# A convolution's output kept by tokens, normalised on TensorE by diagonal matmuls

## What was changed

- The convolution swaps its operands: u is the stationary operand and the taps move, so its result has 128 tokens on partitions and 128 channels of 16 classes of tokens in the row. VectorE adds the bias and writes it to `c_tok`; nothing of it goes to DRAM. u gets two columns of zeros ahead (`uph` is 130 wide).
- Mean and variance come from `bn_stats` (three parts of each of 16 rows) and `bn_aggr` on VectorE, not from matmuls.
- Normalising is part of the turn back to channels on partitions: `turn0` multiplies each 128x128 block by a diagonal matrix of the inverse root (as bf16 high and low part) and adds the mean's rows with a matrix of ones.
- silu(z) of 20 tiles, not 4, is worked out ahead and kept in `szt` (partly in `hT`).
- Layer 0's gate is multiplied into the output weights by GpSimd, in 16 pieces loaded as float32; the output tiles are then added to x straight from PSUM.
- The channels of a block are in another order, and the weights are permuted on the host to match. The order of `later` and of the banks is changed.

```diff
-Z_AHEAD, OUT_LAG, TURN_LAG = 6, 9, 22
+Z_PRE, Z_ROOT, Z_ROW = 20, 14, 17
+OUT_LAG, TURN_LAG = 10, 23
...
-LATER_Z = {n: k for k, n in enumerate((1, 3, 5, 7, 8, 10, 11, 13, 14, 16, 17, 19))}
+LATER_A = {n: k for k, n in enumerate((26, 28, 34, 38))}
+LATER_Z = {n: k + 4 for k, n in enumerate((0, 1, 4, 5, 12, 13, 16, 17))}
...
-    cTb = ar.alloc([8, S], BF16)
+    c_tok = ar.alloc([16, D], BF16)
...
+    diag = ar.alloc([16, 2, 128], BF16)
+    rowm = ar.alloc([16, 128], BF16)
...
+    def szt(t4, cc):
+        return szt0[:, cc, :] if t4 == 0 else hT[:, cc, (t4 - 1) * 512:t4 * 512]
+    def gt(t4, cc):
+        return gt0[:, cc, :] if t4 == 0 else c_flat[:, (t4 - 1) * 4096 + cc * 512:(t4 - 1) * 4096 + cc * 512 + 512]
...
-                e.wait_ge(sem["c"], 4 * co + j + 1)
-                e.dma_start(out=c_d[co][:, 4 * j:4 * j + 4, :], in_=cph[:, 4 * j:4 * j + 4, :]).then_inc(c_out[j], 16)
...
-        e.wait_ge(sem["rstd_c"], 1)
-        e.wait_ge(sem["nmr"], 1)
-        for k in range(2):
-            e.dma_start(out=st_d[k].rearrange("(q i) -> q i", i=128), in_=st[0:128:8, 2 * k + 1, :]).then_inc(st_out, 16)
-        e.wait_ge(st_out, 32)
-        for r in range(4):
-            for k, S_ in ((0, S2), (1, S1)):
-                e.dma_start(out=S_[:, r * 512:(r + 1) * 512],
-                            in_=st_d[k:k + 1, r * 512:(r + 1) * 512].broadcast_to([128, 512])).then_inc(st_in[r], 16)
...
-                    mm = e.matmul(banks[b][:, o + shift:o + 128],
-                                  lhsT=tapm[m // 2 % 3][:, 3 * (g % 8) + shift, :, :].rearrange("p a c -> p (a c)"),
-                                  rhs=uph[cc % 2][:, g, 0:128 - shift], start=(shift == 0), stop=(shift == 2))
+                    mm = e.matmul(banks[b][:, o:o + 128], lhsT=uph[cc % 2][:, g, 2 - shift:130 - shift],
+                                  rhs=tapm[m // 2 % 3][:, 3 * (g % 8) + shift, :, :].rearrange("p a c -> p (a c)"),
+                                  start=(shift == 0), stop=(shift == 2))
             mm.then_inc(sem["conv_mm"], 1)
-        def conv_stats(m):
-            e.wait_ge(sem["c"], m + 1)
-            e.matmul(banks[6][:, :], lhsT=class_sum, rhs=cph[:, 4 * (m % 4):4 * (m % 4) + 4, :],
-                     start=(m == 0), stop=(m == 31)).then_inc(sem["s1_mm"], 1)
-            e.wait_ge(sem["csq"], m + 1)
-            e.matmul(banks[7][:, :], lhsT=class_sum, rhs=csq[m % 4][:, :],
-                     start=(m == 0), stop=(m == 31)).then_inc(sem["s2_mm"], 1)
+        def rows_turn():
+            e.wait_ge(sem["nmr_lo"], 1)
+            take(6, "nmrT", 1)
+            e.transpose(out=bankb[6][:, 0:128], in_=nhl[:, :], identity=ident).then_inc(sem["nmr_tr"], 1)
+        def turn0(n):
+            t4, cc = divmod(n, 8)
+            b = 6 + n % 2
+            if cc == 0:
+                e.wait_ge(sem["diag"], t4 + 1)
+            take(b, "sn", n + 1)
+            for k in range(4):
+                q, out = 4 * t4 + k, banks[b][:, 128 * k:128 * k + 128]
+                c_ = c_tok[:, q, 128 * cc:128 * cc + 128]
+                e.matmul(out, lhsT=c_, rhs=diag[:, q, 0, :], start=True, stop=False)
+                e.matmul(out, lhsT=c_, rhs=diag[:, q, 1, :], start=False, stop=False)
+                mm = e.matmul(out, lhsT=ones_b, rhs=rowm[:, q, :], start=False, stop=True)
+            mm.then_inc(sem["turn0_mm"], 1)
...
-        for n in range(32 + CONV_LAG + 1):
-            if n == CONV_LAG + 1:
-                take(6, "s1", 1)
-                take(7, "s2", 1)
+        for n in range(32 + CONV_LAG):
             if n < 32:
                 ag_tile(n)
-            elif n < 36:
+            else:
                 z_tile(n - 32)
             if 0 <= n - CONV_LAG < 32:
                 conv_tile(n - CONV_LAG)
-            if n - CONV_LAG - 1 >= 0:
-                conv_stats(n - CONV_LAG - 1)
-        for n in range(4, 8):
+            if n in LATER_A:
+                later(LATER_A[n], 6 + LATER_A[n] % 2)
+        for n in range(CONV_LAG, Z_PRE):
+            if n == Z_ROW:
+                rows_turn()
             z_tile(n)
         for n in range(TAIL):
+            if n < 32:
+                turn0(n)
+            if Z_PRE + n < 32:
+                z_tile(Z_PRE + n)
             if 0 <= n - OUT_LAG < 32:
                 out_tile0(n - OUT_LAG)
-            if 8 <= n + Z_AHEAD < 32:
-                z_tile(n + Z_AHEAD)
             if n in LATER_Z:
-                later(LATER_Z[n], 6 + LATER_Z[n] % 2)
+                later(LATER_Z[n], later_bank(n))
...
-        e.wait_ge(sem["var"], 1)
-        e.activation(out=st[:, 1, :], in_=st[:, 1, :], func=AF.Ln, bias=epsb[:, 0:1], scale=1.0).then_inc(sem["lnvar"], 1)
-        e.wait_ge(sem["lnvar"], 1)
-        e.activation(out=st[:, 1, :], in_=st[:, 1, :], func=AF.Exp, scale=-0.5).then_inc(sem["rstd_c"], 1)
-        rows_back(7)
-        for n in range(4):
+        for n in range(Z_PRE):
+            if n == Z_ROOT:
+                e.wait_ge(sem["var"], 1)
+                e.activation(out=lnv, in_=mv[:, :, 1], func=AF.Ln, bias=epsb[:, 0:1], scale=1.0).then_inc(sem["lnvar"], 1)
+                e.wait_ge(sem["lnvar"], 1)
+                e.activation(out=rc, in_=lnv, func=AF.Exp, scale=-0.5).then_inc(sem["rstd_c"], 1)
             silu_z(n)
         for n in range(TAIL):
             if n < 32:
                 silu_c(n)
-            if n >= 1 and n + 3 < 32:
-                silu_z(n + 3)
+            if Z_PRE + n < 32:
+                silu_z(Z_PRE + n)
...
+        def channel_stats(q, part):
+            first, last = ((0, 512), (512, 896), (896, 1024))[part]
+            e.bn_stats(out=bnst[:, q, 6 * part:6 * part + 6], in_=c_tok[:, q, first:last]).then_inc(sem["bn"], 1)
...
-                if m >= 4:
-                    e.wait_ge(sem["s1_mm"], m - 3)
-                    e.wait_ge(sem["csq"], m - 3)
-                    e.wait_ge(c_out[j], 16 * cc)
-                bias = vecs[:, V_CONVB + 16 * cc + 4 * j:V_CONVB + 16 * cc + 4 * j + 4]
-                e.tensor_tensor(out=cph[:, 4 * j:4 * j + 4, :], in0=banks[4 + m % 2][:, :].rearrange("p (g i) -> p g i", g=4),
-                                in1=bias[:, :, None].broadcast_to([128, 4, 128]), op=ALU.add).then_inc(sem["c"], 1)
+                if m == 0:
+                    e.wait_ge(sem["cbias_in"], 16)
+                e.tensor_tensor(out=c_tok[:, :, o:o + 32].rearrange("p q (k c) -> p k q c", k=4),
+                                in0=banks[4 + m % 2][:, :].rearrange("p (k q c) -> p k q c", k=4, q=16),
+                                in1=cbias[:, o:o + 32].rearrange("p (k c) -> p k c", k=4)[:, :, None, :].broadcast_to([128, 4, 16, 8]),
+                                op=ALU.add).then_inc(sem["c"], 1)
+                if 16 <= m:
+                    e.wait_ge(sem["c"], 16)
+                    channel_stats(m - 16, 0)
+                if 28 <= m:
+                    e.wait_ge(sem["c"], 28)
+                    for q in range(4 * (m - 28), 4 * (m - 28) + 4):
+                        channel_stats(q, 1)
+            if n in LATER_A:
+                later(LATER_A[n], 6 + LATER_A[n] % 2)
...
-        for k, b in ((0, 6), (1, 7)):
-            e.wait_ge(sem[("s1_mm", "s2_mm")[k]], 32)
-            if k == 0:
-                e.wait_ge(sem["conv_mm"], 32)
-            e.tensor_reduce(out=st[:, k, :], in_=banks[b][:, :].rearrange("p (s i) -> p i s", s=4),
-                            axis=mybir.AxisListType.X, op=ALU.add).then_inc(sem[("s1", "s2")[k]], 1)
-        e.wait_ge(sem["s1"], 1)
-        e.tensor_scalar(out=st[:, 0, :], in0=st[:, 0, :], scalar1=1.0 / D, scalar2=None, op0=ALU.mult).then_inc(sem["mu"], 1)
-        e.wait_ge(sem["mu"], 1)
-        e.tensor_tensor(out=st[:, 2, :], in0=st[:, 0, :], in1=st[:, 0, :], op=ALU.mult).then_inc(sem["mu2"], 1)
-        e.wait_ge(sem["mu2"], 1)
-        e.wait_ge(sem["s2"], 1)
-        e.scalar_tensor_tensor(out=st[:, 1, :], in0=st[:, 1, :], scalar=1.0 / D, in1=st[:, 2, :],
-                               op0=ALU.mult, op1=ALU.subtract).then_inc(sem["var"], 1)
...
+        e.wait_ge(sem["c"], 32)
+        for q in range(16):
+            channel_stats(q, 2)
+        e.wait_ge(sem["bn"], 48)
+        for q in range(16):
+            a = e.bn_aggr(out=mv[:, q, :], in_=bnst[:, q, :])
+        a.then_inc(sem["var"], 1)
         e.wait_ge(sem["rstd_c"], 1)
-        e.scalar_tensor_tensor(out=st[:, 3, :], in0=st[:, 0, :], scalar=-1.0, in1=st[:, 1, :],
-                               op0=ALU.mult, op1=ALU.mult).then_inc(sem["nmr"], 1)
-        def normalised(n):
-            t4, cc = divmod(n, 8)
-            cols = slice(t4 * 512, (t4 + 1) * 512)
-            if cc == 0:
-                e.wait_ge(st_in[t4], 32)
-            if n == 0:
-                e.wait_ge(sem["c_moved"], 128)
-            if n >= 1:
-                e.wait_ge(sem["cnm"], n)
-            e.tensor_tensor(out=t1[:, :], in0=cTb[:, cc, cols], in1=S2[:, cols], op=ALU.mult).then_inc(sem["cn"], 1)
```

(222 more changed lines are left out.)

14 lines of the change are left out of this document (3 added, 11 removed).

## The program it belongs to

```python
def conformer_conv_mixer(h, w_in, conv_w, conv_b, ln_g, ln_b, w_out):
    proj = h @ w_in
    val, glu_gate, z = jnp.split(proj, 3, axis=-1)
    u = val * jax.nn.sigmoid(glu_gate)
    u = lax.conv_general_dilated(
        u, conv_w[:, None, :], window_strides=(1,), padding=[(CONV_WIDTH - 1, 0)],
        dimension_numbers=("NWC", "WIO", "NWC"), feature_group_count=D_CONV) + conv_b
    u = jax.nn.silu(layer_norm(u, ln_g, ln_b))
    return (u * jax.nn.silu(z)) @ w_out

for layer in range(DEPTH):
    shift, scale, gate = ada_modulation(c, ada_w[layer], ada_b[layer])
    h = rms_norm(x, norm_g[layer]) * (1.0 + scale) + shift
    ...
    x = x + gate * y
```

## Where the time went without the edit

| | |
|---|---|
| time, median of 3 runs | 1226.42 us (1226.36 to 1226.5) |
| the profiled execution | 1222.93 us, span of its slowest core 1221.4 us |
| TensorE matmul (PE) busy | 1095.0 us, 90% |
| VectorE (DVE) busy | 852.1 us, 70% |
| ScalarE (ACT) busy | 761.0 us, 62% |
| GpSimd (POOL) busy | 259.7 us, 21% |
| output tile times gate, VectorE (L1098) | 0.685 us each |
| GpSimd product of 128x512 bf16 (L1391, layer 1) | 1.040 us each |

### One profiled run, no edit

One profiled execution on the slowest core, in us unless ns is written; L12 is line 12 of the kernel. 1 busy time (PEld: TensorE's weight loads), 2 busy tenths in 40 slices (PEclk: granted clock), 3 DMA queues, 4 the chain that ended last, 5 costly groups with the idle time before them and its releaser, 6 DMA issues.

```text
span 1221.4 us, 28592 instructions; the slowest of 8 cores (1212.7 to 1221.4 us)
## 1 busy us (share of the span) xinstructions
PE 1095.0 (90%) x9163; PEld 660.6 (54%) x9312; DVE 852.1 (70%) x1374; ACT 761.0 (62%) x1631; POOL 259.7 (21%) x288
## 2 busy tenths in 40 slices
PE   1289999579987899999999999999999999999898
PEld 1244555334433456666666666666666666666543
DVE  2445667538998657867867877776876876876786
ACT  4231222234565477887887887887888888888810
POOL 2303344211221421211121121111211211211100
PEclk9579999879988999999999999999999999999899
DMA  9926787786500731230330330330320320310523
GB/s 235 208 40 127 147 198 165 168 165 112 86 1 1 120 63 18 46 57 12 52 58 4 60 57 2 62 57 3 62 50 9 62 49 10 63 36 10 156 121 155
DMA packets 73070, 94.87 MB, mean 78 GB/s; under 512 B 37952, under 2 KB 46944, under 8 KB 72928
## 3 DMA queue, kind: packets, MB, share of 16 engines
q0 software_dynamic: 22032, 48.87, 25.0%
q1 hardware_dynamic: 34384, 39.98, 10.6%
q10 hardware_dynamic: 16512, 4.19, 1.6%
HBM read 121.42 MB, written 20.46 MB: 116 GB/s over the span
## 4 chain that ended last, share of the span: by engine, by line
PE 79%; issue 5%; ACT 5%; DMA 5%; DVE 4%; SPq 1%; POOL 1%; DVEq 0%; ACTq 0%; another core or an unknown queue 0%; POOLq 0%
PE bank L604 35%; PE bank L471 9%; PE bank L591 8%; PE bank L639 6%; PE bank L673 4%; PE bank L508 3%; DMA xs<-x 3%; PE bank L665 3%; PE bank L656 2%; PE bank L521 2%; PE bank L488 2%; ACT arena L885 1%; SPq L335 1%; POOL arena L1290 1%; ACT L885 1%
## 5 line engine op out<-in xcount | busy, mean ns | idle before, releaser
L604 PE MATMUL bank<-hT,arena 128*128 128x512 bf16 x2001 | 474.7, 379 | 3.1 <-ACT arena L837 0.5
L604 PEld LDWEIGHTS bank<-hT,arena 128*128 128x128 bf16 x2048 | 192.6, 98 | 186.6 <-issue 1.2
L885 ACT ACTIVATE arena<-bank,arena 128x256 bf16<-128x256 f32 (+1 forms) x768 | 276.9, 425 | 17.6 <-PE bank L639 16.3
L1150 DVE SCALAR_TENSOR_TENSOR arena<-bank,gq,arena 128x512 bf16<-128x512 f32 x192 | 208.5, 1127 | 85.1 <-ACT arena L840 83.9
L1391 POOL TENSOR_TENSOR arena<-arena 128x512 bf16<-128x512 bf16 x96 | 99.6, 1040 | 491.8 <-DVE arena L1174 485.0
L639 PE MATMUL bank<-arena 128*128 128x256 bf16 (+1 forms) x768 | 118.9, 250 | 19.0 <-ACT arena L860 12.1
L591 PE MATMUL bank<-arena,hT 128*128 128x128 bf16 x2048 | 124.7, 219 | 0.0
L591 PEld LDWEIGHTS bank<-arena,hT 128*128 128x128 bf16 x2048 | 119.9, 106 | 3.0 <-issue 2.0
L471 PE MATMUL bank<-hT,arena 128*128 128x512 bf16 x508 | 116.5, 385 | 5.1 <-DVE hT L986 3.4
L1202 DVE TENSOR_TENSOR arena<-arena 128x512 bf16<-128x512 bf16 x176 | 83.6, 475 | 50.7 <-ACT arena L885 49.8
L837 ACT ACTIVATE arena<-bank,epsb 128x512 f32<-128x512 f32 x96 | 66.2, 690 | 77.0 <-remote 48.1
(11 more groups left out here) (108 smaller groups left out, 1450.2 us busy)
## 6 DMA issues: line engine op xcount, KB each, us to landing
arena<-w POOLq DMA_DIRECT2D x80, 256.0 KB, 5.3
arena<-ada_w POOLq DMA_DIRECT2D x24, 512.0 KB, 8.0
xs<-x SPq DMA_DIRECT2D x16, 512.0 KB, 18.6
y<-xs SPq DMA_DIRECT2D x16, 512.0 KB, 2.6
arena<-w POOLq DMA_DIRECT2D x8, 512.0 KB, 9.9
conv_in<-arena SPq DMA_DIRECT2D x32, 128.0 KB, 5.0
arena<-conv_in SPq DMA_DIRECT2D x8, 512.0 KB, 5.0
conv_out<-arena SPq DMA_DIRECT2D x32, 128.0 KB, 5.2
```

Of the source, the lines that this page charges most:

```text
L604: mm = e.matmul(banks[b][:, :], lhsT=w[:, dc, :], rhs=hT[:, dc, r * 512:(r + 1) * 512], start=(dc == 0), stop=(dc == 7))
L885: x = e.activation(out=dst[:, off:off + ncol], in_=banks[4 + a % 2][:, off:off + ncol], func=AF.Exp, scale=rk)
L1150: a = e.scalar_tensor_tensor(out=dst.rearrange("p (j i) -> p j i", j=4), in0=banks[ITEM_BANK[it]][:, :].rearrange("p (i j) -> p j i", j=4) ...
```

## A guess before measuring

TensorE was taken to bound the kernel around this stage, but to idle or run at a lower clock within it. 49 - 7.7 - 17 = 24 us gained gave 1202 us, range 1192 to 1215.

## Measured

New time over old: 1.0029, so close to no change.

The change made the kernel slightly slower: 1229.88 us (median of 8 runs, lowest 1227.78) against 1226.39 us before. The ratio is 1.0029, 95% interval [1.0017, 1.0041].

A forecast was written before the change was run, and what follows sets the result against it.

The forecast's parts named there:

- 49 us of idle time and slow clock: Convolution's end to layer 1: 36.9 us of TensorE idle time in four stretches plus 12 us of lower clock can be had.
- Dropping the sums: Two sums per convolution tile go from TensorE, 0.43 us each, 13.8 us over 32.
- the turns by diagonals: Turning and normalising a tile takes TensorE 12 matmuls of 128 columns, 0.67 us; 32 tiles add 21.5 us.
- Twenty tiles of silu(z) ahead: After the convolution, eleven z tiles at about 1.8 us cover the new statistics chain, estimated at 15 us.
- VectorE no longer sets the pace at the end: From 340 us three of VectorE's five passes per tile leave: about 2.4 us per step against TensorE's 2.5.
- Its diagonals and statistics: Three diagonal batches and the bn_stats cost VectorE some 25 us, mostly under other work.
- Layer 1 is unchanged: Layer 1 stays as it was, so the 24 us gained before it are all on the path.
- 17 us of waits and slow clock: Tap matrices after 208 us, GpSimd normalisation and last evictions at the stage's end stay: 17 us left for them.
- 7.7 us of added work: TensorE's net extra work in this stage, after the sums go and the turns are added.
- The strongest way to slower: Folding weights takes 101 us unoverlapped, 238 to 339 us; kernel takes 1238 us. Half likelier with two buffers. Slower overall: 0.04.

## Looking back

### Why the prediction was wrong

The forecast was 1202 us, 24 us faster; the kernel took 1229.88 us, ratio 1.0029. The main cause: TensorE stood still twice, 14.3 and 27.5 us on the slowest core, for loads of modulation weights that GpSimd, which runs its list in order, could not issue, because they stood behind a late tap matrix and behind 16 products of the new folding. With those six loads put earlier in the list, and nothing else altered, the kernel took 1202.65 us (ratio 0.9841, interval 0.9791 to 0.9892), against 1.0029 with them where the change put them. Moving the first pair alone gave a ratio of 0.9943, the later four alone 0.9916.

- *49 us of idle time and slow clock can be had where TensorE always has work.* Right as a bound. With the first pair of loads early and the folding out (layer 0's gate left out of the computation) idle time from 208 to 396 us fell from 36.9 to 8.8 us, and the ratio was 0.9712, 35 us below the kernel before.
- *Dropping the sums saves 13.8 us of TensorE, the turns by diagonals add 21.5 us.* The turns are right in size: twelve matmuls of one take from 272.98 to 273.64 us, 0.66 us against the 0.67 assumed. The 13.8 us were read from the kernel before, whose sums are gone; no run puts them back alone.
- *Twenty tiles of silu(z) ahead cover a chain of statistics of about 15 us.* Right, though no row stood behind the 15 us. The last convolved tile is written from 249.97 us and the first mean rows stand at 263.49, 13.5 us later; TensorE works without a gap from 257.83 to the first turn at 267.38:

```profile
257.83 4.48 PE L532 MATMUL bank<-hT,arena 128*128 128x512 bf16 x20
262.14 0.22 PE L509 MATMUL bank<-cstb,arena 128*128 128x128 bf16 x1
262.20 5.34 PE L532 MATMUL bank<-hT,arena 128*128 128x512 bf16 x23
267.38 0.22 PE L521 MATMUL bank<-arena 128*128 128x128 bf16 x1
```

- *VectorE no longer sets the pace at the end: about 2.4 us per step for it, about 2.5 for TensorE.* Right in direction: 35.43 of 56 us busy from 340 us, where it was 49.13, and TensorE 55.58. In these 56 us VectorE added 23 output tiles, so a step took it 1.5 us and TensorE 2.4; VectorE had more room than forecast. Its diagonals and statistics, put at some 25 us, took 31.2 us (7.7 and 23.5).
- *Layer 1 is unchanged, so all of it is on the path.* Right: from its first matmul to the end the slowest core took 822.8 us before (1221.4 - 398.6) and 823.3 after (1228.1 - 404.8).
- *17 us of waits and slow clock stay.* This is the step that failed: 49 us stayed. From 208 to 396 us TensorE was idle for 44.6 us, where it had been for 36.9, and the lower clock cost it 4.5 us more (19.39 x 0.11 + 2.00 x 0.50 + 9.95 x 0.14, busy time by the clock's shortfall, from the short windows in the last section). With 49 us left of the 49 that could be had, and 7.7 us of added work, the sum makes the kernel 8 us slower; the spans of the slowest cores grew by 6.7 (1221.4 to 1228.1). That the two 49s agree is chance: there was more idle time and less slow clock.
- *Why those 17 us were wrong.* They were set aside for the waits that the kernel had before, tap matrices and the last evictions; the new order of GpSimd's list was not followed against TensorE's. Each `later` in TensorE's list is a wait for one load, so step 34 of the first stage needs the load of part 2 and step 4 of the last stage that of part 6, and both could be read in the changed kernel.
- *The strongest way to slower: folding takes 101 us if nothing overlaps and holds the first output tile; with two buffers about half is likelier, and it ends as that tile is due.* So the sum held nothing for it. The size with two buffers was right: from 254.88 to 300.34 us, 45.5 us. The place was wrong. Folding hurt not at the output tile, step 10 of the last stage, but six steps sooner, through a load that stood behind it. The output tile was the second line of the same cost: with the loads early it waited 8.5 to 12.6 us, so that folding did not end as that tile was due. Leaving folding out as well gave another 14 to 16 us.

Could the loads have left GpSimd's list? The Trainium skill, "DMA: Bandwidth & Descriptors", section "SWDGE vs HWDGE vs iDMA", states that a DMA which changes the type is issued from GpSimd alone. These loads turn float32 into bf16, and all of them were issued from GpSimd; no run here tried another engine, so none shows that rule; the runs show that another place in the same list is enough.

### What to carry to other kernels

When work is added to the list of an engine that also issues loads, follow each load behind it to the first wait for it, in the other engines' order: a load that nothing urgent needs still stops TensorE if its matmul stands in TensorE's list. Issue a load where its slot comes free, within a long loop if need be, and price the loop by its whole length (here 45.5 us for 20.7 us of products), not by the engine's share of busy time, which was only 23% over the kernel. Reckon the cost of the clock in windows short enough to tell work from idle time. When a restructuring measures as nothing, list what the bottleneck engine waited for before judging its parts: this one gained some 23 us once six loads were moved.

### What the runs showed of the hardware

A wait costs more than its length, by the clock after it. TensorE had worked at the full level (2.4 GHz, granted 1.00) until 280 us; through the second wait, of 27.5 us, the granted clock fell to 0.50, the lower level of 1.2 GHz; the first 2.00 us of work after it ran at that level, and the clock was 0.86 on average in the ten microseconds that followed. The windows of core 6 of the changed kernel (length, then PE, PEld, DVE, ACT, POOL; granted clock; DMA share; GB/s); the first follows the wait of 14.3 us:

```profile
230.00:250.00 20.00, 19.39 (x141) 11.75 (x145) 14.13 (x26) 3.58 (x6) 0.00 (x0) 0.89 0.12 20
270.00:280.00 10.00, 9.89 (x107) 6.28 (x106) 5.58 (x9) 5.50 (x8) 6.53 (x7) 1.00 0.27 86
290.00:300.00 10.00, 0.00 (x0) 0.00 (x0) 0.00 (x0) 0.00 (x0) 6.75 (x8) 0.50 0.29 96
300.00:310.00 10.00, 2.00 (x29) 1.97 (x31) 0.85 (x2) 0.20 (x1) 1.95 (x4) 0.50 0.65 106
310.00:320.00 10.00, 9.95 (x81) 5.53 (x82) 2.30 (x5) 4.71 (x7) 0.53 (x1) 0.86 0.64 107
```

By such windows the clock cost TensorE 4.5 us after its two long waits, and about 11 us before the change, where the idle time from 208 to 396 us was less (36.9 us against 44.6) but lay in many gaps between pieces of work. Whole stretches hide this: over them the same product gives 12 us for the changed kernel too (14.08 x 0.23 + 51.95 x 0.17), because it charges busy time with a clock that was low mostly while TensorE stood still. In two windows of core 0 before the change TensorE worked for 7.36 and 6.66 of 10 us, and the granted clock was 0.84 and 0.67 on average:

```profile
360.00:370.00 10.00, 7.36 (x31) 2.97 (x32) 9.69 (x15) 5.35 (x9) 2.71 (x2) 0.84 0.00 1
370.00:380.00 10.00, 6.66 (x30) 3.07 (x31) 8.69 (x14) 6.29 (x10) 0.00 (x0) 0.67 0.01 2
```

The matmuls of z and of the output tiles, the same before and after, show it: their mean length fell from 411 to 390 and from 396 to 379 ns. That is why TensorE's busy time fell although it had more matmuls. Two lines of the page before, then two of the page after (busy us, mean ns, idle us before):

```profile
L508 PE MATMUL bank<-hT,arena 128*128 128x512 bf16 x252 | 66.5, 411 | 18.3 <-ACT arena L799 18.0
L521 PE MATMUL bank<-arena 128*128 128x512 bf16 x245 | 62.0, 396 | 5.9 <-DVE arena L1098 5.2
```

```profile
L532 PE MATMUL bank<-hT,arena 128*128 128x512 bf16 x245 | 59.7, 390 | 2.2 <-DVE arena L1035 1.3
L545 PE MATMUL bank<-arena 128*128 128x512 bf16 x245 | 58.1, 379 | 0.6
```

VectorE and GpSimd get in each other's way. The same VectorE product (of L1086 and L1087) took 0.68 us, or 1.75 to 1.92 us where GpSimd began a folding product about as early or earlier. Where VectorE began first, at 269.34, its product took 0.68 us and the GpSimd one 1.54 instead of 1.28. VectorE, then GpSimd, changed kernel, core 6:

```profile
264.01 0.68 DVE L1087 TENSOR_TENSOR arena<-cstb,arena 128x512 bf16<-128x512 bf16 x1
...
266.90 1.92 DVE L1087 TENSOR_TENSOR arena<-cstb,arena 128x512 bf16<-128x512 bf16 x1
...
269.34 0.68 DVE L1086 TENSOR_TENSOR arena<-cstb,arena 128x512 bf16<-128x512 bf16 x1
269.94 1.75 DVE L1087 TENSOR_TENSOR arena<-cstb,arena 128x512 bf16<-128x512 bf16 x1
```

```profile
266.98 1.28 POOL L1386 TENSOR_TENSOR arena<-arena,gate_rep 128x512 bf16<-128x512 f32 x1
268.99 0.58 POOL L1376 DMA_DIRECT2D arena<-wo  x1 [0.73 <-POOL arena L1386]
269.61 1.54 POOL L1386 TENSOR_TENSOR arena<-arena,gate_rep 128x512 bf16<-128x512 f32 x1
```

The mean of the four of L1087 is 1.26 us; in the kernel without folding it is 0.68 us:

```profile
L1087 DVE TENSOR_TENSOR arena<-cstb,arena 128x512 bf16<-128x512 bf16 x4 | 2.7, 683 | 0.0
```

That agrees with the Trainium skill, "SBUF — State Buffer", section "SBUF: two separate sides": a VectorE operation with two SBUF inputs and a GpSimd operation that reads SBUF take turns at one pair of ports, for a whole instruction. TensorE waited for none of these VectorE products here.

The statistics by `bn_stats` took 0.68, 0.54 and 0.28 us for 512, 384 and 128 elements per partition, and the aggregates (18 values to a mean and a variance) 0.18 us each, 23.5 us in all for VectorE, mostly under TensorE's work.
